# A hybrid decoder step on one core: decode attention beside the first expert slots instead of beside the first weight pass

## The chip, the core and the metric

The kernel runs on one NeuronCore of a Trainium2 chip. Its engines are TensorE (PE in the profile; its weight loads are PEld), VectorE (DVE), ScalarE (ACT), GpSimd (POOL) and SyncE (SP). They run their instruction streams in order, each on its own, and wait for each other by semaphores. SP, ACT and POOL also issue transfers; 16 DMA engines carry them out. The metric is the device time of one launch in microseconds; lower is better.

## What is computed

The reference is one layer of a decoder for two groups of rows: 512 prompt rows (four tiles of 128) and 32 sample rows (8 sequences of 4 new tokens). All numbers are 32-bit floats.

```python
h = rms_norm(x, norm_g); proj = h @ w_in          # qa ka va qb kb vb gb ga gb_pre
o_a = sb_attend(qa, k, v)        # prompt: its own keys; sample: 4096 cached tokens + 4 new
st, o_b = retention(qb, kb, vb)  # state carried over chunks, stored at the end
x = x + (sigmoid(ga_pre) * (o_a @ w_a_up) + sigmoid(gb_pre) * (ob @ w_b_up)) @ w_out
h2 = rms_norm(x)
# experts: 8 heads x 16 of 16384 rows for every token
s = (h2 @ w_q) against sub_keys; top-16 of 16 x 16 sums; g = softmax(top)
x = x + sum(g * gelu(u[e] . h2) * v[e])           # u and v are tables of 16384 x 1024
x = x + sigmoid(rms_norm(x) @ w_ple_gate) * (p_emb @ w_ple)
```

The sample rows read 32 pages of 128 tokens for each of the 8 sequences from `cache_k` and as many from `cache_v`, through a page table. In each page a token's row is 8 heads of 64, 2 KB. Both caches together are 512 pages of 256 KB, 134.2 MB.

## The kernel before, in words

**Mixer.** Everything up to the experts' scores is done in two passes over the weights, for two groups: the first holds tiles 0 and 1 and the sample rows, the second tiles 2 and 3. A pass has the stages N (norm), Q, A (prompt attention), R (rotary projections), T (retention), G (gate), M (merge), O (output) and K (queries for the experts). Its weights come in pieces of 512 KB on SP's queue into six buffers (`load_weights`, line 447); most of its matmuls are in `project` (line 460). T of the first group also takes the eight stored states of the sample rows in and out, through two buffers.

**Experts.** The rows of the experts are worked in 34 slots: eight for each prompt tile, two for the sample rows. A slot gathers 16 transfers of rows of `u` and 16 of rows of `v`, of 128 rows of 4 KB each (`gather`, line 2301, POOL). The `u` rows are multiplied with the token's row on DVE (`dve_dots`, line 2202), and the `v` rows are weighed on PE (`pe_weigh`, line 2290, four steps `a` of 16 matmuls as the profile counts them). Both kinds share a ring of 16 buffers: `v` of slot i goes where `u` of slot i+1 has been used, and `u` of slot i+2 where `v` of slot i has been used.

**Decode attention.** It goes through 64 units of four pages. In each unit PE turns the keys (`turn_keys`, line 820), ACT copies them out of PSUM (line 1321), PE multiplies them with the queries (`scores`, line 833), and eight units later weighs the values (`weigh_values`, line 888); line 871 turns the weights. Keys have two buffers of one unit, values too. POOL brings pages in pairs with an indirect transfer (line 2497), each row of which is two tokens, 4 KB, from indices that DVE lists at the start (`dve_list_pages`).

**Order.** Each engine's stream is written once, in an order that a table of due times fixes. The unit of time is a slot; the first pass lies before slot 0, and a `Background` emits each piece of the mixer and of decode when its due time is passed. So an engine does the pieces strictly one after another, whichever is ready. The two tables that matter here are

```python
SPANS = {0: (-2.0, -1.0), 1: (0.1, 13.9)}                       # first and second pass
lo, hi = out[0, "A"][0], out[0, "K"][0] + 1.5 * out[0, "K"][1]  # decode: within the first pass
```

Decode's buffers lie in the ring of the experts' rows, so POOL gathers no row for slot 0 until decode's output is kept (`pool.wait_ge(o_kept, 2 * DECB)`).

Of the kernel before, what the change touches and what calls it, by code (L numbers as in the profile page):

```python
# [14 lines left out]
P = 128  # L15
# [26 lines left out]
def const_layout():  # L42
    sizes = dict(ident=128, tri=128, ones=512, diag_mask=128, decay=RH * 128, q_decay=RH * 128,
                 k_decay=RH, s_decay=RH * NS, s_q_decay=RH * NS, s_block=DECB * NS,
                 s_k_decay=DECB * RH, carry_in=128, carry_all=128, spread=128, select=32,
                 new_mask=DECB * NS, cos=TILES * 64, sin=TILES * 128, iota=16, pair=1, eps=1)
# [14 lines left out]
def const_array():  # L61
# [32 lines left out]
    c["pair"][:] = (p % 64)[:, None]  # L94
# [65 lines left out]
def memory_of(q):  # L160

    f, b, h = F_AT, KV_AT, HREP_AT
    if q == 0:
        return dict(hT=f, X0=h, JUNK0=h + 3072,
                    QT=f + 3328, QK=f + 4352, PARTS1=f + 5888, SQ=f + 6400, QG=f + 7424,
                    QTs=RING_AT + 15 * D, KTs=RING_AT + 15 * D + 128, Vs=RING_AT + 15 * D + 256,
# [3 lines left out]
                    QM=h + 7680, KM=h + 8704, SB=b + 2048,  # L170
                    OBT=h + 1536, GATE=f + 3328, PARTS6=h + 7168,
                    SG=f + 7424, M=h + 4096, MTMP=h + 7680, PARTS7=h + 8704, SGA=h,
                    MT=f + 3328, H2=f + 5376, X=(b + 2048, b + 3072), GAIN=f + 8960, hT2=f + 3328,
                    KEYS=h + 1536, KEYT=f, QROW=f + 2048, QP=XB_AT)
# [13 lines left out]
DECODE_UNITS = 4 * 2 * DECB  # L188
# [13 lines left out]
SPANS = {0: (-2.0, -1.0), 1: (0.1, 13.9)}  # L202


def stage_times():
# [12 lines left out]
    lo, hi = out[0, "A"][0], out[0, "K"][0] + 1.5 * out[0, "K"][1]  # L218
# [32 lines left out]
def bass_decoder_step(nc, ins, outs, consts):  # L251
# [6 lines left out]
    with ctx:  # L258
# [53 lines left out]
        DG = small(2, TOPK, 32)  # L312
        ring = [mem(RING_AT + k * D, D) for k in range(TOPK)]
# [5 lines left out]
        table = mem(RING_AT + 15 * D + 768, DECB * PAGES).bitcast(I32)  # L319
# [41 lines left out]
        def take_next(g, kind):  # L361
            k = turns.get((g.no, kind), 0)
            turns[g.no, kind] = k + 1
            if g is FIRST:
                return take({"projection": k % 2, "turn": 2 + k % 2, "all": k % 4}[kind])
# [149 lines left out]
        PERIODS = 2 * DECB  # L515
        MERGE = ["gp0", "bu0", "gp1", "bu1", "ga0", "au0", "ga1", "au1"]
        plan = {}

        def plan_decode():

            out = {}

            def turn(*what):
                out[what] = take(4 + len(out) % 2)
            for a in range(2):
                for half in range(2):
                    turn("keys", 0, a, half)
            for u in range(DECODE_UNITS + 10):
                p, r = u // 4, u % 4
                if u + 1 < DECODE_UNITS:  # L530
                    turn("keys", u + 1, 0, 0)
                    turn("keys", u + 1, 0, 1)
                if r == 1 and p >= 4 and p % 2 == 0:
                    turn("output", p // 2 - 2)
                if r == 1 and p < PERIODS:
                    turn("new_weights" if p % 2 else "new_scores", p // 2)
                if r == 2 and 1 <= p <= PERIODS:
                    turn("carry", p - 1)
                if r == 3 and 1 <= p <= PERIODS:
                    turn("weights", p - 1)  # L540
                if u + 1 < DECODE_UNITS:
                    turn("keys", u + 1, 1, 0)
                    turn("keys", u + 1, 1, 1)
            return out

        for q, stage in STAGES:
# [4 lines left out]
            elif stage == "Q":  # L551
                pr = Products(g, ["qa", "ka", "va"], "projection", g.tiles, all_sampled(3))
                plan[q, "Q"] = pr, [take_next(g, "turn") for _ in pr.turned(2)]
                if g.sample:
                    plan["decode"] = plan_decode()
            elif stage == "A":
                at_once = [2] if g is FIRST else [2, 3]
                out_bank = 3 if g is FIRST else 4
                plan[q, "A"] = ([(take(0), take(1)) for _ in g.attended],
                                [[take(b) for b in at_once[0:1 + ((t + 1) * hb > 4)]] for t, hb, h in g.attended],  # L560
                                [take(out_bank) for _ in g.attended])
# [3 lines left out]
            elif stage == "T":  # L565
                own = None
                work = [(t, h) for t in g.tiles for h in range(RH)]
                if g is FIRST:
                    uses = [take(0) for _ in work], [take(1) for _ in work], [take(2 + m % 2) for m in range(len(work))]
                else:  # L570
                    uses = [take(0) for _ in work], [take(1 + m % 2) for m in range(len(work))], [take(3 + m % 2) for m in range(len(work))]
# [12 lines left out]
            elif stage == "K":  # L584
# [7 lines left out]
                for n, (c, t) in enumerate(q_items):  # L592
                    w_last[q, f"wq{c}"] = q_use[n]
        for t in GATE_ORDER:
# [14 lines left out]
        keys_in, values_in = sems("keys_in", 4), sems("values_in", 4)  # L609
        pages_listed = sem("d_pages_listed")  # L610
        q_block, scores_done, zn_ln, an_arg, an_put = (
            sem("d_" + n) for n in ("q_block", "scores_done", "new_ln", "new_argument", "new_weights"))
        z_put, z_ln, total_put, arg_put = (sem("d_" + n) for n in ("logits", "ln", "total", "argument"))
        w_put, values_used, o_copied, o_kept = (sem("d_" + n) for n in ("weights", "values_used", "o_copied", "o_kept"))
# [62 lines left out]
        KP = [[mem(RING_AT + D * (2 * k + a), 2, 512) for a in range(2)] for k in range(2)]  # L677
        KPT = mem(RING_AT + 4 * D, 2, HP, 512)
        Zd, Ed, Cd, Ad = (mem(RING_AT + 8 * D + 512 * k, 512) for k in range(4))
        AdT = mem(RING_AT + 10 * D, 4, 2, 2, 32)  # L680
        Od = mem(RING_AT + 10 * D + 512, 512)
        VP = [[mem(RING_AT + D * (11 + 2 * k + a), 2, 512) for a in range(2)] for k in range(2)]
# [1977 lines left out]
```

## Time and profile before

| | |
|---|---|
| median of 3 runs | 2602.97 us (2593.73 to 2610.28) |
| profiled execution: its own time, its span | 2608.34 us, 2606.1 us |
| PE / DVE / ACT / POOL busy, share of the span | 66% / 49% / 19% / 58% |
| moved by DMA | 851.97 MB, mean 327 GB/s |
| of it on POOL's queue / on SP's and ACT's | 715.22 MB / 127.94 MB |
| first gather of a `u` row | 807.75 us |

Times in the rows are microseconds from the span's start. A row of a table by stretches gives, for each engine, the busy time and in brackets the instructions; then the TensorE clock that was granted (1.00 is full), the mean busy share of the 16 DMA engines, and what they moved in GB/s. A row of a group of instructions ends with busy time, mean ns of one, idle time before them and what ended it. Of a transfer issued on SP or ACT only the issue is an instruction; its landing is told beside it. One matmul of 32-bit floats in the program is two instructions in the profile.

### The profile page before, as it was taken

Reading aid. Unit: us, or ns where it says so; the run is one execution under the profiler, and the core shown is the slowest. Engines: PE = TensorE matmul, PEld = TensorE weight load, DVE = VectorE, ACT = ScalarE, POOL = GpSimd, SP = SyncE. Lnnn points to the kernel's source line nnn. Section 1 sums busy time; section 2 is a strip of 40 time slices with the busy share of each in tenths; the row PEclk is TensorE's granted clock in tenths of the full one; section 3 lists DMA queues with packets and bytes.
Section 4 is the critical chain, followed back from the end, with each engine's and each line's share of the span. In section 5 each row is a group of like instructions: output and inputs, shape, how many; then the busy total and the mean of one; then the engine's idle time right before and its main releaser. Section 6 shows DMA issues by size and latency. Waiting matters only on the chain.

```text
span 2606.1 us, 29446 instructions
## 1 busy us (share of the span) xinstructions
PE 1709.9 (66%) x10884; PEld 800.4 (31%) x10884; DVE 1269.2 (49%) x3203; ACT 505.2 (19%) x1062; POOL 1507.8 (58%) x1428
## 2 busy tenths in 40 slices
PE   6899889899989666776796879423231232326637
PEld 2555655554534334333232324100000000002212
DVE  2321321201215667756547564456757557575561
ACT  1533534433522123101011201000000000001211
POOL 1133443423326466756756665777777777777873
PEclk9999988899999787797998989656565665557778
DMA  6566896766878999899999998999999999999996
GB/s 215 180 211 233 298 345 240 262 215 241 287 251 287 333 370 341 303 384 353 370 383 405 400 370 329 373 343 402 381 383 365 344 378 383 389 357 374 351 405 243
DMA packets 269692, 851.97 MB, mean 327 GB/s; under 512 B 30896, under 2 KB 40400, under 8 KB 268912
## 3 DMA queue, kind: packets, MB, share of 16 engines
q0 software_dynamic: 197376, 715.22, 74.0%
q1 hardware_dynamic: 69776, 127.94, 13.7%
q10 hardware_dynamic: 2400, 6.95, 0.7%
q8 instruction: 88, 1.44, 0.2%
q14 instruction: 52, 0.43, 0.0%
HBM read 832.43 MB, written 17.56 MB: 326 GB/s over the span
## 4 chain that ended last, share of the span: by engine, by line
POOL 27%; PE 15%; DMA 10%; issue 8%; DVE 2%; ACT 1%; POOLq 0%; ACTq 0%; DVEq 0%
POOL arena L2301 26%; DMA arena<-in_peer_v_dram,arena 7%; PE ps L460 6%; PE ps L2290 4%; PE ps L1136 2%; DMA arena<-in_w_in_dram 1%; PE ps L1101 1%; POOL arena L2298 1%; DVE arena L2202 1%; DMA arena<-in_w_out_dram 0%; PE ps L782 0%; DMA arena<-in_peer_w_q_dram 0%; PE ps L780 0%; DMA arena<-in_peer_u_dram,arena 0%; PE ps L1068 0%
## 5 line engine op out<-in xcount | busy, mean ns | idle before, releaser
L2202 DVE CUSTOM_DVE_ANT_0 arena<-arena 128x1024 f32<-128x1024 f32 x544 | 645.6, 1224 | 447.2 <-DMA arena<-in_peer_u_dram,arena 441.2
L2301 POOL DMA_INDIRECT arena<-in_peer_u_dram,arena x544 | 608.1, 1118 | 326.0 <-issue 158.7
L2290 PE MATMUL ps<-arena 128*32 128x512 f32 x2176 | 376.0, 819 | 600.1 <-DMA arena<-in_peer_v_dram,arena 600.1
L2301 POOL DMA_INDIRECT arena<-in_peer_v_dram,arena x544 | 612.8, 1126 | 212.1 <-issue 159.8
L460 PE MATMUL ps<-arena 128*128 128x512 f32 (+1 forms) x1472 | 664.2, 604 | 19.6 <-DMA arena<-in_w_in_dram 9.6
L460 PEld LDWEIGHTS ps<-arena 128*128 128x128 f32 (+1 forms) x1472 | 270.6, 189 | 376.0 <-issue 343.7
L2290 PEld LDWEIGHTS ps<-arena 128*32 128x32 f32 x2176 | 79.1, 133 | 839.2 <-issue 838.4
L2497 POOL DMA_INDIRECT arena<-in_cache_v_dram,arena x128 | 125.2, 978 | 336.9 <-PE ps L888 315.9
L2497 POOL DMA_INDIRECT arena<-in_cache_k_dram,arena x128 | 121.3, 947 | 184.1 <-PE ps L820 145.2
L1321 ACT ACTIVATE arena<-ps 128x512 f32<-128x512 f32 x256 | 140.3, 594 | 283.5 <-PE ps L820 277.9
L820 PE MATMUL ps<-arena 128*128 128x128 f32 x1024 | 147.1, 287 | 33.9 <-ACT arena L1321 18.2
L820 PEld LDWEIGHTS ps<-arena 128*128 128x128 f32 x1024 | 117.3, 146 | 93.8 <-issue 70.3
L2265 ACT ACTIVATE arena<-ps 128x16 int32<-128x16 f32 x34 | 6.2, 182 | 567.9 <-PE ps L2257 567.9
L707 PE MATMUL ps<-arena 128*128 128x128 f32 (+1 forms) x352 | 55.0, 295 | 71.1 <-DVE arena L1677 26.3
L888 PE MATMUL ps<-arena 128*32 128x512 f32 x512 | 79.2, 651 | 6.6 <-DMA arena<-in_cache_v_dram,arena 6.4
L2257 PE MATMUL ps<-arena 128*32 128x8 f32 x1088 | 18.0, 191 | 96.6 <-DVE arena L2193 96.6
L707 PEld LDWEIGHTS ps<-arena 128*128 128x128 f32 (+1 forms) x352 | 42.9, 155 | 109.0 <-issue 42.0
L833 PE MATMUL ps<-arena 128*32 128x128 f32 x2048 | 75.2, 289 | 0.7 <-ACT arena L1321 0.7
L833 PEld LDWEIGHTS ps<-arena 128*32 128x32 f32 x2048 | 56.1, 115 | 15.5 <-issue 12.7
L1849 DVE COPY arena<-ps 128x1 f32<-128x1 f32 x16 | 2.5, 157 | 116.7 <-PE ps L859 116.7
L1136 PE MATMUL ps<-arena 128*128 128x512 f32 x128 | 57.5, 602 | 0.0
L2257 PEld LDWEIGHTS ps<-arena 128*32 128x32 f32 x1088 | 15.3, 132 | 130.1 <-DVE arena L2193 112.3
(223 smaller groups left out, 1712.3 us busy)
## 6 DMA issues: line engine op xcount, KB each, us to landing
arena<-in_w_in_dram SPq DMA_DIRECT2D x104, 512.0 KB, 8.8
arena<-in_peer_w_q_dram SPq DMA_DIRECT2D x32, 512.0 KB, 9.1
arena<-h_for_experts POOLq DMA_DIRECT2D x80, 128.0 KB, 9.7
arena<-in_peer_u_dram,arena POOLq DMA_INDIRECT x544, 8.8
arena<-in_peer_v_dram,arena POOLq DMA_INDIRECT x544, 7.6
arena<-in_w_b_up_dram SPq DMA_DIRECT2D x16, 512.0 KB, 9.1
arena<-in_w_out_dram SPq DMA_DIRECT2D x16, 512.0 KB, 7.4
arena<-in_x_prompt_dram SPq DMA_DIRECT2D x8, 512.0 KB, 6.2
```

What stands on the lines that cost most here:

```text
L460: last = pe.matmul(bank[0:rows(t), :], x[:, c, cs], weight(pe, g.no, name, c), start=(c == 0), stop=(c == nd - 1))
L707: last = pe.transpose(bank[:, k * P:k * P + n], src[0:n, k * P:(k + 1) * P], ident[0:n, 0:n])
L820: last = pe.transpose(bank[:, (2 * k + j) * P:(2 * k + j + 1) * P], KP[i % 2][a][:, j, hp * P:(hp + 1) * P], ident)
L833: last = pe.matmul(ps[32 * k:32 * k + 32, 6, r * P:(r + 1) * P].rearrange("p (j i) -> p j i", j=2), Qb[:, p // 2 % 2, hp, :], pages[:, k / ...
L888: last = pe.matmul(ps[32 * k:32 * k + 32, 7, :], AdT[:, r, j, a, :], VP[i % 2][a][:, j, :], start=(m == 0 and r == 0 and k > 0), stop=(m = ...
L1136: last = pe.matmul(bank[0:n, :], XT[:, c, 0:n], WG[k][:, c, :], start=(c == 0), stop=(c == DC - 1))
L1321: freed(act.activation(KPT[:, i % 2, 2 * half:2 * half + 2, 256 * a:256 * a + 256], src, ACT.Copy), use)
L2202: dve.tensor_tensor_reduce(ring[j], ring[j], HREP[:, g, :], 1.0, 0.0, ALU.mult, ALU.add, A16[:, p, 4 * g + a:4 * g + a + 1]).then_inc(u_us ...
L2257: last = pe.matmul(ps[32 * b:32 * b + 32, 5, g * 8:g * 8 + 8], ident[:, 32 * g:32 * g + 32], EG[:, p, :, 4 * b:4 * b + 4], start=True, sto ...
L2290: last = pe.matmul(ps[32 * g:32 * g + 32, V_SUM + n, :], DG[:, p, 4 * g + a, :], ring[4 * a + g][:, n * 512:(n + 1) * 512], start=(first_o ...
L2301: pool.indirect_dma_start(ring[j], None, table, bass.IndirectOffsetOnAxis(ap=IDX[:, i % 3, 4 * g + a:4 * g + a + 1], axis=0)).then_inc(row ...
L2497: pool.indirect_dma_start(dst.rearrange("p j n -> p (j n)"), None, cache, bass.IndirectOffsetOnAxis(ap=KIDX[:, at:at + 1], axis=0)).then_i ...
```

## The change

1. Decode attention moves: its due times are now -0.9 to 7.0, behind the first pass and beside the expert slots 0 to 7 (`DECODE_SPAN`).
2. The second pass moves from 0.1 to 13.9 to 7.1 to 13.9 (`SPANS`).
3. Pages are loaded one by one, as rows of 2 KB: SP issues the keys', ACT the values' (`load_pages`). Each page's number is first read from the table in SBUF into a register. POOL issues no page; DVE lists no pages.
4. Decode's buffers move out of the ring into the space from `DEC_AT`, which covers the six weight buffers and more. Weights of the second pass are loaded only when decode's output is kept. The gathers of slot 0 no longer wait for decode.
5. Decode uses PSUM banks 0 to 4 with semaphores of its own, and the first pass has five banks instead of four.
6. The four steps by which PE turns a period's weights are four 128 x 128 transposes instead of 16 products of 64 columns.

```diff
-SPANS = {0: (-2.0, -1.0), 1: (0.1, 13.9)}
+SPANS = {0: (-2.0, -1.0), 1: (7.1, 13.9)}
+DECODE_SPAN = (-0.9, 7.0)
+DEC_AT = KV_AT + 2 * D
...
-    lo, hi = out[0, "A"][0], out[0, "K"][0] + 1.5 * out[0, "K"][1]
+    lo, hi = DECODE_SPAN
     out["decode"] = (lo, (hi - lo) / (DECODE_UNITS + 12))
...
+        def load_pages(eng, cache, u, dst, landed):
+            pages = ins[cache][0].rearrange("n p h d -> n p (h d)")
+            for k in range(4):
+                at = u // 8 * PAGES + (1 - u // 4 % 2) * 16 + 4 * k + u % 4
+                page = eng.value_load(table[0:1, at:at + 1], min_val=0, max_val=ins["cache_k"].shape[1] - 1)
+                eng.dma_start(dst[:, k, :], pages[bass.ds(page, 1)].rearrange("a p d -> p (a d)")).then_inc(landed, 16)
...
         def act_decode(act):
+            def values(u):
+                if u >= 2:
+                    act.wait_ge(values_used, u - 1)
+                load_pages(act, "cache_v", u, VP[u % 2], values_in[u % 2])
...
+            yield decode_when(0)
+            act.wait_ge(h2_stored, 16 * FIRST.ln)
+            act.wait_ge(kd_stored, 16)
+            act.wait_ge(table_in, 16)
+            past(act, "pe", 0, "K")
+            values(0)
+            values(1)
...
+                if 2 <= u - 6 < DECODE_UNITS:
+                    values(u - 6)
...
+                def keys(u):
+                    if u >= 2:
+                        sp.wait_ge(keys_turned, HP * (u - 1))
+                    load_pages(sp, "cache_k", u, KP[u % 2], keys_in[u % 2])
+
+                def load_cache():
+                    n = DECODE_UNITS
+                    for u in range(n):
+                        keys(u)
+                    sp.wait_ge(keys_turned, HP * n)
+                    sp.wait_ge(o_kept, 2 * DECB)
...
                 g, a = SECOND, AREA[1]
                 load_x(g)
+                sp.wait_ge(table_in, 16)
+                sp.wait_ge(xd_stored, 16 * FIRST.ln)
+                sp.wait_ge(h2_stored, 16 * FIRST.ln)
+                load_cache()
                 load_weights(sp, 1, "gb0", 0)
...
-                pool.wait_ge(pages_listed, 1)
-                for i in range(2):
-                    keys(i)
-                for i in range(2):
-                    values(i)
-                for i in range(2, DECODE_UNITS + 8):
-                    if i < DECODE_UNITS:
-                        keys(i)
-                    if i >= 10:
-                        values(i - 8)
                 pool.wait_ge(h2_stored, 16 * FIRST.ln)
                 wait_full(pool, plan[0, "K"][0][3])
                 for g in range(4):
                     load_h_rows(pool, 0, g)
-                pool.wait_ge(o_kept, 2 * DECB)
-                pool.wait_ge(v_stored, 16 * FIRST.n)
                 pool.wait_ge(idx_put, 2)
```

How this moves instructions is seen at three places. A row is one kind of matmul or transfer with its line in that kernel, and how many follow one another.

On PE, in stage A of the first pass, before:

```order
L768 MATMUL ps<-arena 128x128 x4
L833 MATMUL ps<-arena 32x128 x16
L820 MATMUL ps<-arena 128x128 x8
L794 MATMUL ps<-arena 64x128 x4
L780 MATMUL ps<-arena 128x256 x2
L782 MATMUL ps<-arena 128x256
L820 MATMUL ps<-arena 128x128 x8
```

and with the change (737, 763, 749 and 751 are the lines that were 768, 794, 780 and 782: the scores, outputs and suffix sums of the attention):

```order
L737 MATMUL ps<-arena 128x128 x4
L763 MATMUL ps<-arena 64x128 x4
L749 MATMUL ps<-arena 128x256 x2
L751 MATMUL ps<-arena 128x256
L737 MATMUL ps<-arena 128x128 x4
L763 MATMUL ps<-arena 64x128 x4
```

Decode's rows (820 and 833) no longer stand between the steps of the attention, and so it is in all stages from A to K of the first pass.

On PE, around the first step of slot 0 that weighs rows of `v` (2256 was 2290), with the change (787, 798, 858 and 843 are decode's keys, scores, values and weights):

```order
L787 MATMUL ps<-arena 128x128 x16
L798 MATMUL ps<-arena 32x128 x16
L829 MATMUL ps<-arena 128x1
L832 MATMUL ps<-arena 128x1
L858 MATMUL ps<-arena 32x512 x4
L2256 MATMUL ps<-arena 32x512 x8
L787 MATMUL ps<-arena 128x128 x16
L798 MATMUL ps<-arena 32x128 x16
L858 MATMUL ps<-arena 32x512 x4
L843 MATMUL ps<-arena 128x128 x4
```

Between the last matmul of the first pass and this step PE now has the keys of 14 units to turn, and from then on two or three units between any two such steps. Before, projections of the second pass stood there.

On SP, behind the first pass, before:

```order
L447 DMA arena<-in_peer_w_q_dram 128x2x512 x4
L447 DMA arena<-in_w_in_dram 128x2x512 x2
L2431 DMA second_tile_scores<-arena 128x2048
L2339 DMA arena<-in_x_prompt_dram 128x1024 x2
L447 DMA arena<-in_w_in_dram 128x2x512 x28
```

and with the change, where the five rows from the register load on are repeated for each of 256 pages of keys:

```order
L448 DMA arena<-in_peer_w_q_dram 128x2x512 x4
L2408 DMA second_tile_scores<-arena 128x2048
L2305 DMA arena<-in_x_prompt_dram 128x1024 x2
L1288 TENSOR_LOAD arena
L1288 ISA x2
L1289 ISA
L1289 DMA arena<-in_cache_k_dram 128x512
```

The weights of the second pass (30 pieces in one row) come behind the last of these pages.

## Rows read from the trace of the kernel before

**Rows 1.** The page: 40 equal slices of the span, in tenths, and GB/s.

```profile
PE   6899889899989666776796879423231232326637
DMA  6566896766878999899999998999999999999996
GB/s 215 180 211 233 298 345 240 262 215 241 287 251 287 333 370 341 303 384 353 370 383 405 400 370 329 373 343 402 381 383 365 344 378 383 389 357 374 351 405 243
```

**Rows 2.** Table by stretches: prologue, the first pass's end, slots 0-14, the rest.

```profile
0.00:808.00 808.00, 719.41 (x5741) 407.70 (x5742) 180.70 (x445) 312.05 (x604) 254.69 (x277) 0.96 0.70 245
808.00:854.00 46.00, 43.78 (x191) 23.62 (x189) 27.59 (x68) 9.89 (x21) 37.16 (x30) 1.00 0.99 377
854.00:1675.00 821.00, 603.62 (x2841) 269.10 (x2840) 499.36 (x1261) 124.94 (x272) 512.92 (x463) 0.85 0.96 361
808.00:1675.00 867.00, 647.40 (x3031) 292.72 (x3029) 526.95 (x1327) 134.82 (x293) 550.08 (x492) 0.86 0.96 362
1675.00:2606.00 931.00, 343.05 (x2118) 99.98 (x2114) 561.53 (x1433) 58.32 (x167) 702.99 (x660) 0.65 0.98 365
```

**Rows 3.** Groups of instructions: decode on PE, ACT and POOL.

```profile
L820 PE MATMUL ps<-arena 128*128 128x128 f32 x1024 | 147.1, 287 | 33.9 <-ACT arena L1321 18.2 <-DMA arena<-in_cache_k_dram,arena 14.3
L1321 ACT ACTIVATE arena<-ps 128x512 f32<-128x512 f32 x256 | 140.3, 594 | 283.5 <-PE ps L820 277.9 <-DMA out_k_sample_dram<-arena 5.2
L2497 POOL DMA_INDIRECT arena<-in_cache_v_dram,arena x128 | 125.2, 978 | 336.9 <-PE ps L888 315.9 <-issue 21.0
L888 PE MATMUL ps<-arena 128*32 128x512 f32 x512 | 79.2, 651 | 6.6 <-DMA arena<-in_cache_v_dram,arena 6.4
L833 PE MATMUL ps<-arena 128*32 128x128 f32 x2048 | 75.2, 289 | 0.7 <-ACT arena L1321 0.7
L871 PE MATMUL ps<-arena 128*64 128x64 f32 x512 | 18.9, 226 | 0.0
```

**Rows 4.** Table by stretches: the prologue's start, A, T, and K's beginning.

```profile
0.00:88.00 88.00, 60.69 (x200) 27.31 (x200) 19.29 (x42) 17.52 (x36) 8.29 (x12) 1.00 0.58 198
88.00:139.00 51.00, 42.42 (x492) 33.36 (x493) 20.51 (x54) 35.87 (x72) 14.65 (x16) 0.93 0.61 191
289.00:402.00 113.00, 102.80 (x1034) 71.00 (x1036) 38.61 (x97) 46.08 (x107) 46.72 (x49) 0.88 0.81 290
782.00:808.00 26.00, 24.62 (x103) 11.78 (x102) 13.83 (x64) 6.49 (x15) 8.04 (x17) 1.00 0.59 162
```

**Rows 5.** Sums over R, G, M, O (four stretches): all; lines 820, 833, 871, 888.

```profile
sum 416.00, PE 399.49 PEld 204.39 DVE 64.57 ACT 145.00 POOL 123.79; mean PE 99.87 PEld 51.10 DVE 16.14 ACT 36.25 POOL 30.95
sum 416.00, PE 62.40; mean PE 15.60
sum 416.00, PE 30.77; mean PE 7.69
sum 416.00, PE 9.45; mean PE 2.36
sum 416.00, PE 42.79; mean PE 10.70
```

**Rows 6.** Timeline of PE: end of the first pass, start of the second.

```profile
852.87 1.13 PE L1068 MATMUL ps<-arena 128*128 128x128 f32 x8 [0.78 <-ACT arena L1578]
874.00 1.94 PE L707 MATMUL ps<-arena 128*128 128x128 f32 x8 [20.00 <-ACT arena L347]
...
881.38 9.20 PE L460 MATMUL ps<-arena 128*128 128x512 f32 x16 [1.82 <-DVE arena L350]
```

**Rows 7.** DMA between 1100 and 1550: GB/s in 40 slices; issues, us to landing.

```profile
GB/s 401 402 403 408 403 299 394 408 408 409 175 336 360 313 337 397 407 402 409 402 397 307 379 408 401 404 401 404 411 409 409 409 402 398 374 414 409 399 362 412
arena<-in_w_in_dram SPq DMA_DIRECT2D x31, 512.0 KB, 10.9
```

**Rows 8.** Line 2290 on PE between 854 and 1675: busy, instructions.

```profile
854.00:1675.00 821.00, 138.07 (x896) 0.85 0.96 361
```

**Rows 9.** Line 447, SP's issue of a piece of weights: duration in ns.

```profile
L447 SPq DMA_DIRECT2D arena<-in_w_in_dram x104: 367/368/853, 3.6 to 1365.8; - x104
```

More of the change, by code:

```diff
@@ L513, in turned @@
                 return [(n, c, t) for n, (c, t) in enumerate(self.order) if c < blocks]
-        PERIODS = 2 * DECB
         MERGE = ["gp0", "bu0", "gp1", "bu1", "ga0", "au0", "ga1", "au1"]
         plan = {}
[L519 to L544, printed above, removed]
         for q, stage in STAGES:
@@ L567, in bass_decoder_step @@
                 work = [(t, h) for t in g.tiles for h in range(RH)]
[L568 to L571, printed above, removed]
+                uses = [take(0) for _ in work], [take(1 + m % 2) for m in range(len(work))], [take(3 + m % 2) for m in range(len(work))]
                 if g.sample:
@@ L593, in bass_decoder_step @@
                     w_last[q, f"wq{c}"] = q_use[n]
+                if g is FIRST:
+                    plan["decode"] = [(b, n - 1) for b, n in enumerate(bank_uses) if n]
         for t in GATE_ORDER:
@@ L853, in carry @@
                 m = p % 2
-                bank = pe_claims(pe, d["carry", p])
                 pe.wait_ge(total_put, p + 1)
-                pe.matmul(bank[:, 0:1], const("spread")[0:NS, :], tot[0:NS, 2:3], start=True, stop=False)
+                if p:
+                    pe.wait_ge(w_kept, p)
+                if p + 1 < PERIODS:
+                    if m:
+                        pe.wait_ge(zn_put, (p + 1) // 2 + 1)
+                    else:
+                        pe.wait_ge(an_kept, p // 2 + 1)
@@ L861, in turn_weights @@
+                pe.matmul(ps[:, 4, 200:201], const("carry_in"), tot[:, m:m + 1], start=False, stop=True).then_inc(carry_full, 1)
             def turn_weights(p):
-                use = d["weights", p]
-                bank = pe_claims(pe, use)
+                b, m = p // 2, p % 2
                 pe.wait_ge(w_put, p + 1)
-                own = ident.rearrange("p (a s h) -> p s a h", a=2, s=2)
-                at = Ad.rearrange("p (r i j) -> p r j i", r=4, j=2)
-                for r in range(4):
-                    for j in range(2):
-                        for s in range(2):
-                            dst = bank[64 * s:64 * s + 64, r * P + 64 * j:r * P + 64 * j + 64].rearrange("p (a h) -> p a h", a=2)
-                            last = pe.matmul(dst, at[:, r, j, :], own[:, s, :, :], start=True, stop=True)
@@ L2252, in pe_turn_index @@
                 pe.wait_ge(idx_put, 2 * i)
-            else:
-                wait_free(pe, *plan["decode"].values())
             for g in range(4):
```

279 lines of the change are left out of this document (120 added, 159 removed).

## The prediction

> **What bounds the kernel now.** I read the 40 slices first [rows 1]. Through the first 12 slices PE is at 8 or 9 tenths nearly throughout and DMA at 5 to 8; from then on DMA is at 9 and PE falls. So there are two regimes, and the table by stretches gives their borders [rows 2]. In the prologue, up to 808 us where the first `u` row is gathered, PE is busy for 719 of 808 us, and DMA moves 245 GB/s. From 808 to 1675 (the last step that weighs slot 13) DMA moves 362 GB/s at a share of 0.96, while PE is busy for 647 of 867 us. From 1675 on it is DMA alone, 365 GB/s for 931 us. Decode now costs little DMA time: its 134.2 MB are moved while PE is the bound. What it does cost is PE time in the prologue, 147 + 79 + 75 + 19 = 320 us in its four large groups [rows 3].
>
> The change takes decode out of the stretch that PE bounds and puts it where DMA is the bound, and crowds the second pass into half as many slots. So each of the three stretches gets a new length. I take them in turn; all the work from 1675 on stays as it is, since the second pass ends at 13.9 in both tables.
>
> **Prologue.** Now 808 us. Bounds first. At the lowest the first pass is PE's own work without a gap: 719 - 320 = 399 us, and the 27 us that PE idles in the first 88 us, where there is no decode yet [rows 4], together 426. At the highest only decode's PE time in the stretches of projections goes (R, G, M and O: 62 + 31 + 9 + 43 = 146 us [rows 5]), and everything else stays as long as it is: 808 - 146 = 662. Between these I go by stage. The start stays: 88. In R, G, M and O PE is at 399 of 416 us [rows 5], so these are bound by PE and shrink by what decode took: 416 - 146 = 270. Stage A (51 us now) and T (113 us) are chains between PE, ACT, DVE and the states' transfers, in which decode fills PE to 42 of 51 and 103 of 113 us [rows 4]. There decode's time comes back in part only, because without it PE waits for the chain. I take three quarters of the one, 38, and two thirds of the other, 75. Of the 114 us between the stages (808 less the stretches named and K's 26), most of which is decode, I leave 25 for emptying and filling the chains. K's beginning stays at 26 [rows 4]. Sum: 88 + 38 + 270 + 75 + 25 + 26 = 522 us. So the prologue gives back some 286 of the 320 us, and not more, as decode's matmuls were also the filling of the first pass's gaps.
>
> **Slots 0 to 7.** Decode can't start with the first gather: SP's and ACT's page loads wait for the end of the first pass, 46 us later [rows 2], then SP stores the second tile's scores; with the first page's landing I take 60 us. From there to the end of slot 6 these must land: the 134.2 MB of pages, and seven slots of `v` and seven of `u` rows, 14 x 16 x 128 x 4 KB = 117.4 MB; 251.6 MB. The row nearest to this mixture (gathers of 4 KB rows on POOL's queue beside 2 KB rows on SP's) is the stretch 808 to 1675, 362 GB/s [rows 2]: 695 us. So 60 + 695 = 755. The ends: the best slices of the saturated stretch hold 408 to 409 GB/s [rows 7], 615 us and 669 in all; the low end of rate is that of a latency chain, which is the second rival below. PE's work in there (320 us of decode, 7 slots of weighing at 138/14 = 10 us [rows 8]) and ACT's 140 us of key copies [rows 3] lie beside the transfers. The price of the added register loads isn't in the trace. Below it is nothing; above, I set it at an issue by POOL with its indices, 978 ns [rows 3]. For ACT that is 4 x (0.98 + 0.37 of issue [rows 9]) + 4 x 0.59 of copies = 7.8 us in a unit, under the 695 / 64 = 10.9 us of DMA, so I cost it at nothing; should DMA be quicker than 7.8 us a unit, ACT is next. The Trainium skill's page "DMA: Bandwidth & Descriptors", section on latency and other measured facts, gives a tensor load a floor of some 600 ns; by it the unit would have 6.2 us on ACT, and no row of before shows one. Smaller edits: POOL's 128 + 128 indirect issues go, but POOL was not waited for there; the transposes of the weights save part of line 871's 19 us of PE [rows 3], which DMA hides now; the fifth PSUM bank is inside the 522.
>
> **Slots 7 to 14.** Here PE takes over. The second pass is all of PE between 854 and 1675 but the weighing: 604 - 138 - 6 (index turning) = 460 us [rows 2, 8]. With seven slots of weighing, 72, it is 532 us. DMA needs less: 117.4 MB of rows and 45 MB of weights at 362 GB/s is 449 us. Start-up comes on top, for no weight may land before decode's output is kept (the buffers are shared), and the norms go through ACT and DVE first: PE stood 28 us between the last product of the first pass and the first of the second [rows 6]. The rest is waiting in chains with little to fill it. The first pass, by my own sum, has 522 - 399 = 123 us of it, with the states' transfers, which the second has not, and with less weighing in between; I take 40. Sum 532 + 28 + 40 = 600; the ends are 532 + 10 and 532 + 28 + 123 = 683.
>
> **Sum.** 522 + 755 + 600 + 931 = 2808, and the 2 us between the span and the execution's own time (2608.3 against 2606.1): 2810 us. The profiled execution is 5 us above the median shown, which changes nothing at this size. That is 8% slower than before: 286 us given back in the prologue; slots 0 to 14 now take 755 + 600 = 1355 instead of 867, 488 more.
>
> **Rivals.** *The page loads come too late for their buffers.* Keys have two buffers, and SP may load unit u+2 only when PE has turned unit u. Two units then take one load and the PE work of a unit. A piece on SP's queue needed 10.9 us to land in the saturated stretch [rows 7]; with four issues one behind another, each with its register load, and three queues that compete, it is 10.9 + 4 x (0.98 + 0.37) = 16, and may be 18. PE has 320 / 64 = 5 us of decode a unit, 1 of weighing and some waits for ACT, about 9 by my estimate. (18 + 9) / 2 = 13.5 us a unit, 864 us for 64 in place of 695. This decides from 10.9 us a unit on, and gives 2810 + 170 = 2980. For it: the landing times in rows 7; against it: when gathers stall too, the queue empties and pages land sooner. *The second pass is a chain, not PE-bound.* Then its upper end holds, 683: about 2890.
>
> *Not slower at all: everything closes up to its resource.* The mechanism is that idle time in a stage is only the static order's, and not a chain's, so the first pass runs at PE's 426 us, the mixture at 409 GB/s (669) and the second pass at 542. 426 + 669 + 542 + 933 = 2570, 1.5% faster. It decides in stages A and T: PE would have to be at 9 tenths there without decode. For it: R, G, M and O are at 96%. Against it: PE has 27 us of idle in the first 88 us, with no decode, and all three must hold. For the DMA part of this rival the trace shows slices above 400 GB/s [rows 7]. The Trainium skill's page "DMA: Bandwidth & Descriptors", section on bandwidth, says that some 358 GB/s per core of HBM binds such loads; by it these 669 us would be 763. The trace disagrees with that as a ceiling, and the measurement decides. *The change doesn't do what it says:* the due times could be overtaken, with decode pushed past slot 7. PE's order is fixed, and the three places shown have the rows where the table puts them; that would come out as the first rival.
>
> **Chances.** Forecast, with its terms inside their bounds (2700 to 2910): 0.66. Late pages (2910 to 3060): 0.13. Second pass as a chain: 0.09. All closed up: 0.12, of which half gets only part of the way and ends within 1%. About 1% is what a measurement of this kernel can tell from no change. So slower 0.88, same 0.06, faster 0.06. For the range I go from 2660 (prologue at 470, mixture at 390 GB/s and so 705, second pass at 555) to 2980 (late pages).
>
> **What would show it.** The first `u` gather at about 520 us. PE in stages A and T of the first pass well under 8 tenths. Between there and the end of slot 6 DMA at 0.95 or more and 360 GB/s, with TensorE idle for half of the time. Then a stretch of about 600 us with PE at 9 tenths and DMA down to 270 GB/s, and from slot 14 on the same 931 us as before. The forecast is wrong if the first gather comes at 430, if slots 0 to 7 run much under 350 GB/s (late pages: the wait of line 787 for `cache_k` would be long, where 820 has 14 us now [rows 3]), or if slots 7 to 14 keep near 58 us a slot.

## The result and the profile after

The changed kernel takes **2839.65 us** (median of 4 runs, 2833.62 to 2846.97) beside 2599.81 us for the kernel before in the same rounds: a ratio of 1.092, 95% interval [1.087, 1.097]. Forecast were 2810 us, in a range of 2660 to 2980. The profiled execution took 2838.7 us, its span is 2836.0. The page of the kernel after shows the same 40 slices as [rows 1]:

```profile
PE   7798999565566566646788997962323222234647
DMA  5223447878989889889788978679999999999996
GB/s 174 69 97 126 141 144 247 320 235 309 343 325 352 329 320 368 334 322 366 268 298 314 337 290 299 253 303 358 394 376 380 360 315 410 392 388 368 363 394 235
```

In place of two regimes there are four. PE is high for seven slices with DMA at 2 to 5 in most of them; then for some twelve slices neither is full (PE 4 to 6, DMA 7 to 9); then PE is high again with DMA at 6 to 9; only from the 28th slice on it is DMA alone. The table by stretches of the kernel after (columns as in [rows 2]) has its borders at the first gather of `u`, the end of the first pass, the end of slot 6's weighing and the end of slot 13's:

```profile
0.00:475.00 475.00, 414.74 (x1412) 193.93 (x1413) 108.16 (x268) 90.02 (x195) 8.41 (x21) 0.92 0.40 133
475.00:535.00 60.00, 44.32 (x192) 23.92 (x190) 24.51 (x50) 11.12 (x24) 37.65 (x32) 0.90 1.00 389
535.00:1319.00 784.00, 462.36 (x4568) 288.04 (x4568) 283.71 (x748) 207.53 (x430) 252.28 (x236) 0.76 0.88 320
1319.00:1893.00 574.00, 508.27 (x2156) 242.20 (x2152) 281.78 (x691) 107.15 (x217) 234.18 (x218) 0.94 0.81 297
1893.00:2836.00 943.00, 348.58 (x2114) 100.03 (x2114) 566.36 (x1444) 58.88 (x169) 711.14 (x667) 0.65 0.97 365
```

The last stretch runs at the same 365 GB/s as before. Both kernels move 851.97 MB. So one sum serves both; it comes out by construction, and what it tells is where the time is lost: all bytes at 365 GB/s are 2334 us, and each stretch adds its length times (1 - its GB/s / 365), the DMA time lost in it against the rate of the last stretch. Before: 808 x (1 - 245/365) = 266 in the prologue and 7 in slots 0 to 14, together 273, and 2334 + 273 = 2607. After: 475 x (1 - 133/365) = 302, then -4, 97 and 107, together 502, and 2334 + 502 = 2836. **The difference of 229 us is 36 in the prologue, 93 in slots 0 to 7 and 100 in slots 7 to 14.** The prologue became 333 us shorter and still holds more lost DMA time than before, as it no longer moves pages.

What is late in slots 0 to 7 is in the waits of the kernel after, 535 to 1319 us (engine, line and what it waited for: total us, times, longest us):

```profile
PE ps L787 <- DMA arena<-in_cache_k_dram: 229.8, 46, 24.0
PE ps L858 <- DMA arena<-in_cache_v_dram: 35.5, 7, 7.3
POOL arena L2267 <- DVE arena L2168: 252.7, 22, 93.8
DVE arena L1787 <- PE ps L808: 175.9, 8, 49.8
SPq L1288 <- PE ps L787: 383.6, 59, 14.2
```

Lines 787 and 858 answer to 820 and 888 of [rows 3]. Line 820 waited 14 us for key pages; line 787 waits 230 us, while SP waits 384 us for PE to turn a unit before it may load the next. Two key buffers, each side waiting for the other: a loop. POOL's gathers (line 2267) wait for dots on DVE, and DVE waits for decode's scores, so the gathers stand in part behind the same loop (with the third key buffer below, these two waits are 188 and 142 us, not gone). Over half of the loss lies at the start, 195 x (1 - 261/365) = 56 us:

```profile
535.00:730.00 195.00, 118.02 (x1242) 81.48 (x1242) 64.87 (x180) 62.04 (x128) 34.53 (x30) 0.79 0.75 261
```

The price that no row of before showed, the page number in a register, stands in the kernel after as three of SP's instructions (count: min/median/max ns):

```profile
L1288 SPq TENSOR_LOAD <-arena x256: 262/269/492, 531.4 to 1201.5; - x128
L1288 SPq FUSED_REGOPS  x256: 152/152/189, 531.9 to 1201.8; - x128
...
L1289 SPq DMA_DIRECT2D arena<-in_cache_k_dram x256: 337/338/1178, 532.4 to 1202.2; - x128
```

From issue to issue of two pages are 1.10 us (median), of which the load takes 0.27. The Trainium skill's page "DMA: Bandwidth & Descriptors", in the section on latency, gives such a load some 600 ns at least; the trace shows 269.

### The profile page after: what moved, and what is told of

Same layout as the page of the kernel before. It is cut to its first block and busy times, and to the rows that moved or that the text cites. A ratio compares the mean times of both kernels' runs of the same rounds, so it can differ in the third digit from the quotient of the medians.

```text
span 2836.0 us, 31202 instructions
## 1 busy us (share of the span) xinstructions
PE 1778.3 (63%) x10436; PEld 848.1 (30%) x10436; DVE 1264.5 (45%) x3199; ACT 474.7 (17%) x1034; POOL 1243.7 (44%) x1172
## 2 busy tenths in 40 slices
DMA packets 306431, 851.97 MB, mean 300 GB/s; under 512 B 34977, under 2 KB 44354, under 8 KB 305634
## 5 line engine op out<-in xcount | busy, mean ns | idle before, releaser
L2267 POOL DMA_INDIRECT arena<-in_peer_u_dram,arena x544 | 587.6, 1080 | 609.8 <-PE ps L2256 438.7
L2168 DVE CUSTOM_DVE_ANT_0 arena<-arena 128x1024 f32<-128x1024 f32 x544 | 644.1, 1223 | 356.8 <-DMA arena<-in_peer_u_dram,arena 341.1
L787 PE MATMUL ps<-arena 128*128 128x128 f32 x1024 | 182.1, 335 | 284.9 <-DMA arena<-in_cache_k_dram 229.8
L787 PEld LDWEIGHTS ps<-arena 128*128 128x128 f32 x1024 | 142.8, 171 | 355.4 <-DMA arena<-in_cache_k_dram 220.6
L2264 POOL DMA_DIRECT2D arena<-h_for_experts x80 | 40.6, 522 | 450.3 <-DMA h_for_experts<-arena 450.3
L798 PE MATMUL ps<-arena 128*32 128x128 f32 x2048 | 99.7, 357 | 0.7 <-ACT arena L1302 0.7
L2002 DVE TENSOR_TENSOR arena<-ps,arena 128x512 f32<-128x512 f32 (+1 forms) x20 | 13.8, 689 | 169.6 <-PE ps L461 125.1
```

Of the source, the lines that this page charges most:

```text
L787: last = pe.transpose(ps[:, hp % 2, k * P:(k + 1) * P], KP[i % 2][:, k, hp * P:(hp + 1) * P], ident)
L798: last = pe.matmul(ps[32 * k:32 * k + 32, 2, r * P:(r + 1) * P], Qb[:, p // 2 % 2, hp, :], KPT[:, r % 2, hp, k * P:(k + 1) * P], start=(hp ...
L2168: dve.tensor_tensor_reduce(ring[j], ring[j], HREP[:, g, :], 1.0, 0.0, ALU.mult, ALU.add, A16[:, p, 4 * g + a:4 * g + a + 1]).then_inc(u_us ...
L2264: pool.dma_start(HREP[32 * b:32 * b + 32, g, :], src).then_inc(hrep_in[g], 16)
L2267: pool.indirect_dma_start(ring[j], None, table, bass.IndirectOffsetOnAxis(ap=IDX[:, i % 3, 4 * g + a:4 * g + a + 1], axis=0)).then_inc(row ...
```

## The experiments

Each was timed in three rounds beside the kernel before; ratios are to that, with the 95% interval. Stretches come from each kernel's own profile.

**Three key buffers.**

```
-KP = [mem(DEC_AT + 2048 * k, 4, 512) for k in range(2)]
+KP = [mem(at, 4, 512) for at in (DEC_AT, DEC_AT + 2048, DEC_AT + 15360)]
-if u >= 2: sp.wait_ge(keys_turned, HP * (u - 1))
+if u >= 3: sp.wait_ge(keys_turned, HP * (u - 2))     # buffers and semaphores: u % 3
-load_x(SECOND) ahead of load_cache()
+load_x(SECOND) behind it                 # and PE waits on keys_in[u % 3]
```

> The changed kernel with a third buffer for key pages (SP loads unit u once PE has turned unit u-3, not u-2); the second tile pair's rows are loaded after the pages for it. Slots 0 to 6 took 845 us in the changed kernel, 90 more than forecast. If late key pages make that (PE's line 787 waits 230 us for cache_k between 535 and 1319 us), the third buffer takes most of the wait away: the stretch goes to 770 to 800 us, the run to about 2770 to 2795. If the order of decode's pieces among the dots on DVE makes it (the gathers stand still while DVE waits for PE's scores), the wait only changes its name: under 20 us of gain, 2820 or more. If DMA's bytes made it there would be no gain at all.

Measured 2750.9 us, ratio 1.059 [1.054, 1.064]: 89 us less than the changed kernel, more than expected. The waits of PE between 535 and 1230 us in this kernel, and its stretches:

```profile
PE ps L858 <- DMA arena<-in_cache_v_dram: 153.3, 50, 7.7
PE ps L787 <- ACT arena L1302: 54.6, 61, 3.2
PE ps L787 <- DMA arena<-in_cache_k_dram: 24.9, 5, 20.0
```

```profile
535.00:730.00 195.00, 133.64 (x1487) 88.25 (x1487) 75.04 (x198) 70.12 (x146) 49.21 (x44) 0.82 0.91 324
730.00:1230.00 500.00, 323.76 (x3073) 181.17 (x3077) 208.65 (x551) 135.94 (x284) 202.04 (x192) 0.76 1.00 373
1230.00:1810.00 580.00, 509.44 (x2164) 241.92 (x2156) 284.11 (x698) 107.52 (x219) 235.77 (x220) 0.95 0.81 298
```

The wait for keys falls from 230 to 25 us, and DMA is full at last, 373 GB/s from 730 on. The wait for values (153 us) I read as one for DMA itself, whose share is 1.00 there. Lost DMA time in slots 0 to 7 is -3 + 22 - 11 = 8 us in place of 93. From 535 to 730 alone it falls from 56 to 22. SP issues its first key page at 532 us in both kernels, so the moved `load_x` is not the cause, and the granted clock is much the same (0.82 and 0.76 here, 0.76 over 535 to 1319 there). So 85 of the 93 us were the loop of two key buffers, with the gathers that stood behind it. The second pass is as it was.

**Page numbers fixed in the program.**

```
-page = eng.value_load(table[0:1, at:at + 1], ...)
+page = 4 * u + k              # and pages[page:page + 1] in the DMA
```

> The changed kernel with page numbers fixed in the program (pages 0, 1, 2, ...), so that no page number is loaded into a register; it leaves out the page table and reads other pages. The four pages of a unit are issued in about 3.6 us now. If the register loads lengthen the loop of load, turn, load on SP, two units give back about 2 us each to SP and the stretch of slots 0 to 6 loses up to 64 x 1 to 2 us = 60 to 120 us, 2720 to 2780. If the page is late for the landing of its bytes and not for its issue, 0 to 20 us: 2820 to 2840.

Measured 2791.6 us, ratio 1.072 [1.067, 1.077]: 48 us less, between the two expectations. From issue to issue are 0.48 us now, so a unit's last page leaves 3 x 0.62 = 1.9 us sooner. Two units share one turn of the loop: 64 / 2 x 1.9 = 60 us would be all of it. So the register loads lengthen the loop: 48 of these 60 us came off, though ACT and SP have time to spare on average. The run also reads other pages, in order, and takes the loads off ACT's value pages; what these two did to the 48 us is not separated.

**No value pages after the first two units.**

```
 if u >= 2:
-    act.wait_ge(values_used, u - 1)
+    return                    # and PE waits for the first two units only
```

> The changed kernel that loads value pages for the first two units only and weighs these again and again; it leaves out 65 MB of reads. If slots 0 to 6 are bound by what DMA moves (251.6 MB at 320 to 360 GB/s), 180 to 200 us go, to about 2640 to 2660. If they are bound by the chain of key pages and the order of decode on DVE, the bytes left out only leave holes: some 20 to 60 us, 2780 to 2820.

Measured 2724.5 us, ratio 1.047 [1.043, 1.052]: 115 us less, and neither expectation. 65 MB at 365 GB/s are 178 us. DMA was at 295 GB/s from 730 to 1230, so bytes did not bind; but PE's wait for key pages fell only from 230 to 162 us: the loop was still there, and turned faster with DMA less full (9.1 us a unit of keys in place of 10.6):

```profile
PE ps L787 <- DMA arena<-in_cache_k_dram: 162.3, 33, 23.2
```

This run does not separate the loop from the load on DMA; the third buffer does.

**The second pass squeezed, decode left in the prologue** (the kernel before, one number).

```
-SPANS = {0: (-2.0, -1.0), 1: (0.1, 13.9)}
+SPANS = {0: (-2.0, -1.0), 1: (7.1, 13.9)}
```

> The kernel before with the second weight pass due in slots 7.1 to 13.9 in place of 0.1 to 13.9 and nothing else changed: decode stays in the first pass. The prologue stays 808 us and slots 0 to 7 carry rows alone, 117.4 MB at 362 GB/s = 324 us; slots 7 to 14 take what they take in the changed kernel, 573 us, so 808 + 324 + 573 + 931 + 2 = 2638, some 35 us slower than before. If the second pass were as well hidden at half the slots (DMA-bound at 58 us a slot), the time would be that of before, 2600. If the wait for decode's output is what makes slots 7 to 14 long in the changed kernel, this one takes 30 us less there, 2608.

Measured 2686.5 us, ratio 1.032 [1.027, 1.037]: 84 us slower than before, not 35. Its stretches:

```profile
0.00:804.00 804.00, 713.54 (x5741) 405.75 (x5742) 180.77 (x445) 312.08 (x604) 253.69 (x277) 0.97 0.71 247
804.00:1172.00 368.00, 138.17 (x878) 47.02 (x877) 239.76 (x625) 21.10 (x69) 291.62 (x266) 0.66 1.00 382
1172.00:1755.00 583.00, 512.40 (x2152) 244.52 (x2152) 287.64 (x704) 107.60 (x219) 242.84 (x225) 0.94 0.80 294
1755.00:2686.00 931.00, 346.75 (x2114) 101.04 (x2114) 560.14 (x1431) 58.33 (x167) 704.74 (x662) 0.64 0.98 367
```

Seven slots of squeezed second pass take 583 us with no decode near them, so the 574 of the changed kernel are not made by the wait for decode's output: PE is busy for 512 of 583, and DMA loses 583 x (1 - 294/365) = 113 us. My 324 us for the seven slots ahead left out that gathers run on into the free buffers: 368 us at 382 GB/s are 140.6 MB (250 gathers, 131 MB, and the first weights), and seven slots have 117.4. The sum of lost time puts the price at the squeezed pass: 260 - 17 + 113 - 5 = 351, and 2334 + 351 = 2685.

**Decode later by 0.7 slots** (on three key buffers).

```
-DECODE_SPAN = (-0.9, 7.0)
+DECODE_SPAN = (-0.2, 7.0)
```

> Three key buffers, and decode due from slot -0.2 to 7.0 in place of -0.9 to 7.0. With three buffers DMA is at a share of 1.00 and 373 GB/s from 730 to 1230 us, but at 324 GB/s from 535 to 730, where the gathers of v wait behind dots that stand behind decode's first pieces on DVE: 195 x (1 - 324/370) = 24 us. If decode's place ahead of the first dots makes this start, up to 24 us go: 2727 to 2745. If the start is slow because decode's chain has to fill whatever stands beside it, no gain: 2750 or, since decode is crowded into fewer slots, more.

Measured 2743.9 us, ratio 1.054 [1.050, 1.058]; the interval overlaps that of three buffers alone, so a gain of 7 us isn't shown. What it addresses is seen on DVE in the changed kernel (start us, us, line, [idle before <- releaser]):

```profile
561.12 0.24 DVE L1787 SCALAR_TENSOR_TENSOR arena<-ps,arena 32x32 f32<-32x32 f32 x1 [49.76 <-PE ps L808]
...
571.29 0.75 DVE L1805 TENSOR_SCALAR arena<-ps,arena 128x512 f32<-128x512 f32 x1 [8.30 <-PE ps L798]
...
592.46 0.16 DVE L1818 COPY arena<-ps 128x1 f32<-128x1 f32 x1 [15.51 <-PE ps L832]
...
614.43 1.22 DVE L2168 CUSTOM_DVE_ANT_0 arena<-arena 128x1024 f32<-128x1024 f32 x1
```

The last of the first 32 gathers of `u` was issued at 521 us, but the dots of line 2168 begin at 614, behind decode's first pieces. The first gather of `v` moved from 600 us to 565 with decode later, but the run gained little; that decode, crowded into fewer slots, gave the rest back is my reading.

**The border between decode and second pass moved** (on three key buffers): to slots 5, 4, 3 and 2.

```
-DECODE_SPAN = (-0.9, 7.0);  SPANS[1] = (7.1, 13.9)
+DECODE_SPAN = (-0.9, B);    SPANS[1] = (B + 0.1, 13.9)      # B = 5, 4, 3, 2
```

Borders 3 and 2 ran first:

> Three key buffers, decode due from slot -0.9 to 3.0, the second pass from 3.1 to 13.9. Theory: what counts is how long DMA is not at its rate. All bytes are 851 MB; 63 MB are moved by 475 us, the other 788 MB at 365 GB/s take 2159 us, so no border can go below 475 + 2159 + 2 = 2636; with 11 slots for the second pass (PE 460 + 113 = 573 us, DMA 230 MB at 365 = 630 us) DMA is the bound again there, and a start of some 30 us is left: 2640 to 2680. Rival: decode's own chain binds in so short a stretch. ACT issues four pages in 3.6 us, copies keys for 2.4 us and has 2 us of other pieces a unit, 8 us, against 184.6 MB / 64 / 365 GB/s = 7.9 us of DMA: then gathers stand still while it runs, and little is gained, 2700 or more.

> As the one before with the border at slot 2: decode due from -0.9 to 2.0, second pass from 2.1 to 13.9. If only the idle time of DMA counts, this is the same as border 3 or up to 15 us less (2635 to 2680), and never under 2636. If decode's chain binds (8 us a unit on ACT and more on PE, 64 units = 512 us and more for 167.8 MB, which DMA would move in 460 us), this is slower than border 3 by 20 to 60 us.

and then, with what they showed, 4 and 5:

> Three key buffers, decode due from slot -0.9 to 4.0, the second pass from 4.1 to 13.9. Border 3 came out at 2730 (not 2640 to 2680): decode ran to about 1050 us there, 9 us a unit, with DMA at a share of 0.84 to 0.91, so its chain was the bound. At border 4, 218 MB in 4.9 slots at 365 GB/s are 598 us, 9.3 us a unit, and chain and DMA should just balance; the second pass has 10 slots, PE 460 + 103 + 30 = 593 us against 213 MB = 583 us of DMA. Idle DMA time after the prologue would fall from 22 + 106 us in the three-buffer kernel to about 22 + 20: 2665 to 2690. If the chain gives way only in part, 2690 to 2720; not under 2636 in any case.

> The same with the border at slot 5 (decode -0.9 to 5.0, second pass 5.1 to 13.9). Decode's stretch is bound by DMA (235 MB, 644 us, 10 us a unit), the second pass by PE: 460 + 93 + 30 = 583 us for 196 MB, 537 us of DMA, so 46 us of DMA stand idle there: 2332 (851 MB at 365 GB/s) + 302 in the prologue + 22 + 46 = 2700, range 2685 to 2720; border 4 should be 10 to 30 us under it. If the balance of chain and DMA comes later than I think, border 5 is the better of the two.

| border | median us | ratio to before |
|---|---|---|
| 7 | 2750.9 | 1.059 [1.054, 1.064] |
| 5 | 2735.9 | 1.052 [1.047, 1.057] |
| 4 | 2715.9 | 1.043 [1.037, 1.048] |
| 3 | 2730.4 | 1.050 [1.047, 1.054] |
| 2 | 2759.9 | 1.062 [1.058, 1.065] |

Borders 3 and 2 came out as the rival has it: decode's chain binds, and 2 is slower than 3. Border 4 is the best, in the second of its two expectations, and its interval just touches those of its neighbours; border 5 is 16 us over its range. The stretches of border 4 (this profiled execution has a span of 2730 us):

```profile
535.00:700.00 165.00, 115.39 (x1356) 82.21 (x1357) 47.14 (x122) 69.33 (x141) 18.09 (x13) 0.86 0.89 306
700.00:1100.00 400.00, 272.07 (x2794) 163.30 (x2792) 137.39 (x348) 127.48 (x261) 102.86 (x93) 0.81 0.92 336
1100.00:1320.00 220.00, 165.99 (x900) 89.95 (x901) 140.62 (x358) 47.54 (x85) 127.85 (x127) 0.85 0.94 345
1320.00:1800.00 480.00, 406.14 (x1706) 171.19 (x1704) 256.35 (x644) 66.90 (x163) 271.55 (x237) 0.93 0.94 355
```

The second pass now loses 12 + 13 us of DMA time in place of 106. Decode, crowded into fewer slots, loses 27 + 32 in place of 22 - 11: it turns a unit of keys in 8.1 us, and no faster than 7.5 at border 2, and with the gathers behind it on DVE it did not fill DMA. Which link of its chain is the longest is not settled. So what one of the two stretches gains by a moved border, the other loses in good part.

**Value pages issued by SP** (border 4, three key buffers).

```
-ACT: values(u - 6) at the end of loop u
+SP:  values(n - 10) ahead of keys(n)
```

> Three key buffers, border at slot 4 (2716 us), and the value pages issued by SP instead of ACT, key and value pages in turn as their buffers come free. Theory: at border 4 decode's chain is the bound until about 1100 us (DMA at a share of 0.92 there), and ACT is in it: 64 units x 3.6 us of page issue = 230 us stand between its copies of keys, for which PE waits 71 us. Off ACT, that wait and a part of the idle DMA time go (565 us at 327 GB/s against 365: 59 us): 2660 to 2700. Rival: SP, with 7.2 us of issues a unit in one order, holds key pages back behind values that are not free yet, and PE waits for cache_k in place of ACT: 2716 or more, up to 2780.

Measured 2738.6 us, ratio 1.049 [1.045, 1.054]: the rival's case, 23 us above border 4 by the medians, though the intervals still overlap a little. The waits of PE in this kernel, 535 to 1100 us:

```profile
PE ps L787 <- DMA arena<-in_cache_k_dram: 91.6, 34, 16.2
...
PE ps L787 <- ACT arena L1297: 26.2, 36, 1.9
```

The wait for ACT fell from 71 to 26 us as I thought, and one for key pages took its place (24 us to 92). But not for the reason that I gave: SP waited for less than 2 us between 600 and 1000 us. It issued 352 pages in these 400 us, one in 1.14 us, back to back: SP was simply full. A queue that loads page numbers carries some 9 us a unit for both kinds of pages.

**The first pass on four PSUM banks.**

```
+if g is FIRST:
+    return take({"projection": k % 2, "turn": 2 + k % 2, "all": k % 4}[kind])
 return take({"projection": k % 3, "turn": 3 + k % 2, "all": k % 5}[kind])
```

(with A and T of the first pass back on the banks that they had before)

> The changed kernel with the first pass on four PSUM banks as it was before (projections on 2 banks in turn, not 3; one score bank and one suffix bank in A, one score-transpose bank in T), and nothing else. Its prologue took 475 us where I had forecast 522. If the fifth bank is what closed the gaps, the first gather comes at 495 to 520 us and the run takes 20 to 45 us more, 2860 to 2885. If the first pass has few gaps as soon as decode's matmuls are out of its way, under 10 us: 2835 to 2850.

Measured 2842.8 us, ratio 1.092 [1.087, 1.098], against 1.092 for the changed kernel. The first gather comes at 482 us, 8 later, of the 47 by which the forecast was off. So the fifth bank is not what made the prologue short.

**Pages as 64 rows of 4 KB** (three key buffers).

```
-dst[:, k, :]  <-  "a p d -> p (a d)"
+dst[64 * (k % 2):64 * (k % 2) + 64, k // 2 * 2:k // 2 * 2 + 2, :]  <-  "a (p j) d -> (a p) j d", j = 2
```

> Three key buffers, and each page read as 64 rows of 4 KB in place of 128 rows of 2 KB, with the same bytes in as many DMAs (the tokens of a page come to stand in another order in the buffer, so the scores are of other positions). If 2 KB rows cost by their bytes as the 4 KB rows of the gathers do, no change: 2740 to 2762. If a row has a fixed price, for instance a tenth of a 2 KB row's time, half of it goes on 134.2 MB that take some 368 us: 15 to 40 us less, 2710 to 2735. If 64 partitions hold more badly than 128 it is slower, by as much.

Measured 3046.1 us, ratio 1.171 [1.168, 1.174]: 295 us slower than with 2 KB rows. DMA queues from 730 to 1230 us (packets, MB, share of 16 engines), first with 128 rows of 2 KB, then with 64 of 4 KB; q0 has the gathers, q1 and q10 have the pages:

```profile
q0 software_dynamic: 25271, 91.32, 47.8%
q10 hardware_dynamic: 27923, 51.62, 28.3%
q1 hardware_dynamic: 23265, 42.99, 23.8%
```

```profile
q0 software_dynamic: 15347, 55.89, 43.2%
q1 hardware_dynamic: 10439, 34.19, 30.2%
q10 hardware_dynamic: 10437, 34.18, 29.3%
```

A megabyte of pages takes 0.283 x 16 x 500 / 51.62 = 44 us of one DMA engine as 2 KB rows, and some 70 as 4 KB rows to 64 partitions (69 and 71 on the two queues); the gathers beside them go from 42 to 62. So the third of the three cases came out, and not "by as much" as 15 to 40 us but by 295. As 2 KB rows over 128 partitions, pages cost per byte nearly what the gathers' 4 KB rows do (44 to 42): 2 us more for each of 134 MB, over 16 engines, are an estimated 17 us for that part of the change. The Trainium skill's page "SBUF — State Buffer", section on the DMA port swizzle, has DMA's bandwidth depend on how many of 16 ports the partitions reach, and 64 in a row reach half of them. The trace agrees in direction; a run that changes the partitions and not the row was not made.

## Why the prediction was right, and where it was not

The direction and the time held (2810 forecast, 2840 measured, 1% apart), partly by luck, because errors offset each other: -47, +89, -26, +12 by stretch.

**Prologue: 475 us, not 522.** The stages of the first pass in the kernel after, that answer to [rows 4] (start, A, T and K's beginning) and [rows 5] (R, G, M and O):

```profile
0.00:79.00 79.00, 60.20 (x198) 27.20 (x198) 18.44 (x38) 17.35 (x36) 0.20 (x4) 1.00 0.49 163
79.00:119.00 40.00, 23.04 (x124) 15.03 (x124) 15.00 (x37) 17.48 (x32) 0.00 (x0) 0.74 0.16 54
190.00:252.00 62.00, 50.11 (x200) 30.87 (x200) 25.23 (x65) 8.16 (x33) 0.00 (x0) 0.63 0.41 133
447.00:475.00 28.00, 26.29 (x116) 13.38 (x115) 13.33 (x61) 7.74 (x18) 8.21 (x17) 0.98 0.70 196
...
sum 259.00, PE 251.98 PEld 104.67 DVE 33.35 ACT 34.16 POOL 0.00; mean PE 62.99 PEld 26.17 DVE 8.34 ACT 8.54 POOL 0.00
```

Start 79 (88 forecast), A 40 (38), R, G, M and O 259 (270), T 62 (75), K 28 (26), between the stages 7 (25). The mechanism held: the projections are PE's (252 of 259 us), A is a chain with PE at 0.58. T has PE at 50 of 62 us, but not because it has more to do: PE's own work in T was 102.8 - 62.6 of decode = 40 us before, in 251 instructions, and is 50 now, in 200, with a granted clock of 0.63 in place of 0.88. The same 64 matmuls, before and after (busy us, mean ns):

```profile
L996 PE MATMUL ps<-arena 32*128 32x256 f32 x64 | 19.5, 453 | 0.0
L967 PE MATMUL ps<-arena 32*128 32x256 f32 x64 | 30.1, 647 | 0.0
```

No term of the sum had this. What I left between the stages wasn't there. The fifth bank is not why, by the run with four; that decode's matmuls alone had stretched these stages is my reading, and not tested.

**Slots 0 to 7: 844 us, not 755.** This is the step that failed, also by the prediction's own sign of being wrong: DMA ran at 325 GB/s over these 844 us, with line 787 waiting 230 us for keys. I cost the page loads at nothing, as ACT had 7.8 us of work a unit under 10.9 of DMA. The loads were indeed not ACT's limit; they are in the loop of two key buffers, which I had as a rival at 13.5 us a unit and 0.13. PE turned its 64 units between 545 and 1223 us, 10.6 us a unit, and 9.3 with the third buffer, where DMA was the limit. So the loop decides from about 9.3, not 10.9: I had divided the whole stretch by 64, but the last unit of keys is turned 96 us before its end. The rival was right in its place and its signs (line 787's long wait, under 350 GB/s) and half as costly as I priced it, (10.6 - 9.3) x 64, some 85 us of 170; with the third buffer the stretch took 1230 - 475 = 755 us, what the sum had. The 320 us of PE work that I carried over into this stretch were 378, at a granted clock of 0.76 (0.96 in the prologue of before); lines 820 and 787 are the same 1024 matmuls, 287 ns each before [rows 3] and 335 after:

```profile
L787 PE MATMUL ps<-arena 128*128 128x128 f32 x1024 | 182.1, 335 | 284.9 <-DMA arena<-in_cache_k_dram 229.8 <-ACT arena L1302 55.1
```

Two smaller terms in the sum are wrong and offset each other. The 60 us of start were no empty time, for the first gathers ran there at 389 GB/s; and the 251.6 MB left out 28 gathers of `u` ahead (14.7 MB), the first pieces of weights and smaller transfers: 60 us at 389 and 784 at 320 are 274.2 MB. At 362 GB/s these would be 757 us, the 755 of the forecast by accident.

**Slots 7 to 14: 574 us, not 600.** PE is busy for 508 us (532 forecast), of which 58 for weighing (72), and idle for 66 (68). DMA is at 297 GB/s (270 forecast). The kernel before, squeezed alone, shows that this stretch is PE's and has its price without decode. The chain rival (683) was wrong.

**The rest: 943, not 931**, at the same 365 GB/s. Fewer rows had been gathered ahead: 299 gathers of `u` are issued in this stretch after, and 292 before (transfers, us to landing):

```profile
arena<-in_peer_u_dram,arena POOLq DMA_INDIRECT x299, 7.8
arena<-in_peer_u_dram,arena POOLq DMA_INDIRECT x292, 7.8
```

Seven gathers are 3.7 MB, 10 us at 365 GB/s.

**"Everything closes up" (2570)** did not happen, and the profiles say what stood against it. The prologue after loses 302 us of DMA time and before 266. With this prologue, and DMA at 365 GB/s from the first gather to the end, the change is 2334 + 302 = 2636 us, 30 us over the span before. 365 is not a ceiling (the squeezed kernel held 382 for 368 us, above the 358 that the prediction weighs this rival against); but at the 373 that three buffers held for 500 us beside pages, the 274 MB of slots 0 to 7 would take only 16 us less. By unit of decode: the prologue gives back 333 / 64 = 5.2 us, and the unit's 2.1 MB cost 5.7 us of DMA where DMA is full. The best version of it that I ran (three key buffers, border 4) takes 2716 us; no version beat the kernel before.

**Slips in the sums.** 615 + 60 us are 675, not 669, so this rival would be 2576; 62 + 31 + 9 + 43 are 145, not 146; and seven slots at 138/14 are 69 us of weighing, not 72. None moves the forecast by more than 3 us.

## What to carry to other kernels

Where one transfer resource bounds most of a kernel, write its time as bytes over rate plus the time in which it isn't full, and ask of a change what it does to the second term: work moved out of a compute-bound stage takes its transfers along, and a stage that becomes shorter can still lose more. Check pages or tiles with two buffers as a loop (wait, issue, landing, use) against the rate that the rest must leave for them, and not each engine's load by itself; a third buffer gave back 89 of 240 us here. When a term is carried from one stretch to another, look at the granted clock of both. If two loads of opposite kind (here decode, heavy in transfers, and a pass, heavy in PE) are each put in slots of their own, each stretch can be bound by one and leave the other idle, as the two stretches did here.

## What the runs showed of the hardware that I had not expected

- Pages as 64 rows of 4 KB into 64 partitions slowed all of DMA: 249 GB/s in place of 373 (730 to 1230 us), with DMA just as busy (share 1.03 and 1.00).
- A DMA whose page number is loaded into a register costs the issuing queue 1.10 us, one with a fixed address 0.48; SP alone could issue 352 of the first kind in 400 us.
- Gathers with few other transfers ran at 382 GB/s for 368 us (the squeezed kernel), above the 362 of [rows 2] that I had taken for their rate beside weights.
